# Out projection, memory keys and values, and cross-attention of block 3 in one program block; neighbourhood attention in 32-wide pieces

## What was changed

Three things are changed. First, the two program blocks of block 3 become one, with one stream of split weights for the out projection, the queries and the last projection. Second, the keys and values of the memory are made with plain fp32 matmuls, from weights that are loaded unsplit into a ring of eight 256 KB pieces; the values come out token-major, with no transposes. Third, neighbourhood attention takes each head apart: four score matmuls of 32 rows and 64 columns in place of two on the block-diagonal tile, four value products of 32 columns and 64 queries in place of two of 64 columns and 128, one gating product for a quarter in place of four, and the queries are scaled in place.

```diff
-    def spread_q(self, act, i):
-        act.wait_ge(self.q_zeroed, i + 1)
-        for g in range(4):
...
-            self.nc.scalar.activation(out, q, ACT.Copy, scale=NA_D ** -0.5).then_inc(self.q_ready, 1)
+    def scale_q(self, act, i):
+        act.wait_ge(self.taken, self.all_taken - 2)
+        q = self.z[:, i * T:(i + 1) * T]
+        self.nc.scalar.activation(q, q, ACT.Copy, scale=NA_D ** -0.5).then_inc(self.q_ready, 1)
...
-            for p in range(2):
-                rows = slice(64 * p, 64 * p + 64)
-                last = nc.tensor.matmul(core.bank(p), self.qbd[i][rows, r * P:(r + 1) * P], k[rows, s0:s0 + BAND],
+            for g in range(4):
+                rows, to = slice(32 * g, 32 * g + 32), slice(64 * (g % 2), 64 * (g % 2) + 64)
+                q = self.z[rows, i * T + r * COLS_W:i * T + (r + 1) * COLS_W]
+                last = nc.tensor.matmul(core.ps[to, g // 2 * BANK:(g // 2 + 1) * BANK], q, k[rows, s0:s0 + BAND],
                                         start=True, stop=True)
...
             for c in range(BAND // P):
-                for p in range(2):
-                    vt = v[:, (first + c) * P + 64 * p:(first + c) * P + 64 * p + 64]
-                    at = (n % 2) * T + p * BAND + c * P
-                    last = nc.tensor.matmul(core.ps[64 * p:64 * p + 64, 4 * BANK + r * P:4 * BANK + (r + 1) * P],
-                                            vt, pT[:, at:at + P], start=(c == 0), stop=(c == BAND // P - 1))
+                for g in range(4):
+                    vt = v[:, (first + c) * P + 32 * g:(first + c) * P + 32 * g + 32]
+                    at = (n % 2) * T + g // 2 * BAND + c * P + g % 2 * COLS_W
+                    last = nc.tensor.matmul(core.ps[32 * g:32 * g + 32, out:out + COLS_W], vt, pT[:, at:at + COLS_W],
+                                            start=(c == 0), stop=(c == BAND // P - 1))
...
-def out_and_memory(core, a, gain_mem, mix, post, kT, v_tok):
+def memory_and_cross_attention(core, a, gain_mem, mix, posts, kT, v_tok, later):
...
+            def keys(j):
...
+                for r in range(2):
+                    w = piece(2 * j + r)
+                    for k in range(4):
+                        at = (4 * r + k) * MEM
+                        last = nc.tensor.matmul(core.bank(5 + 2 * (j % 2), MEM), w[:, k * P:(k + 1) * P], memT[:, at:at + MEM],
+                                                start=(r == 0 and k == 0), stop=(r == 1 and k == 3))
+                    last.then_inc(kv_used, 1)
+            def values(k):
...
+                for r in range(2):
+                    w = piece(2 * KT + 2 * k + r)
                     for m in range(2):
+                        at = k * MEM + m * P
+                        last = nc.tensor.matmul(core.bank(2 * m + r), memT[:, at:at + P], w[:, :], start=(k == 0), stop=(k == KT - 1))
+                    last.then_inc(kv_used, 1)
...
-                else:
-                    pe.wait_ge(mem_low, 1)
-                    st.product(pe, core.bank(t % 4, MEM), mem, t, MEM, 0, MEM)
...
+            keys(0)
+            pe.wait_ge(post.y_rstd, 1)
+            post.total(pe, 1, 4)
+            for j in range(1, KT):
+                keys(j)
+            for k in range(KT):
+                values(k)
+                if k == 5:
+                    post.next_total(pe, 6)
             for t in range(KT):
...
+                st.product(pe, core.bank(Q_BANKS[t % 3], T), h, Q + t, ready=post.next_made if t == 0 else None, before=KT)
```

More of the change, by code:

```diff
@@ L1867, in divide, with gate @@
                 nc.vector.tensor_scalar(s, s, col[:, c + 4 + p:c + 5 + p], None, ALU.mult).then_inc(self.p_ready, 1)
-        def gate(quarter, g):
-            i, b = divmod(quarter, 4)
+        def gate(quarter):
             dve.wait_ge(self.pv_done, 4 * quarter + 4)
[L1873 to L1876, removed]
+            part = mix[:, quarter * 256:(quarter + 1) * 256]
+            nc.vector.tensor_tensor(part, core.bank(4 + quarter % 4, 256, quarter // 4 * 256), part, ALU.mult) \
+                .then_inc(self.out_gated, 1)
         soft(0)
@@ L1881, in vector @@
             divide(n)
[L1882 to L1885, removed]
+            if n % 4 == 1 and n > 4:
+                gate(n // 4 - 1)
+        gate(N // 4 - 1)
 MIX_COLUMNS = dict(q=0, k=1, na_v=2, a=3, b=4, pool=5, u=6, v=7, na_gate=8, conv_gate=9, pool_gate=10, sg_gate=11)
@@ L2333, in vector @@
             dve.sem_inc(self.conv_gated, 1)
-        for i in range(2):
-            vector.memset(self.na.qbd[i], 0.0).then_inc(self.na.q_zeroed, 1)
         evict(22)
@@ L3197, in output_and_third_mixers @@
             sb, WindowAndHgrn(core, a["w_in_3"][0], c_in, g, mix3, Folded(core, g["final_g_2"], core.eps6, core.eps6)))
-def out_and_memory(core, a, gain_mem, mix, post, kT, v_tok):
+def memory_and_cross_attention(core, a, gain_mem, mix, posts, kT, v_tok, later):
     nc, h = core.nc, core.h
[L3206 to L3210, removed]
+    w_out, w_k, w_v, w_q, w_o = a["w_out_3"][0], a["ca_wk_3"][0], a["ca_wv_3"][0], a["ca_wq_3"][0], a["ca_wo_3"][0]
+    OUT, Q, O, TILES = 0, 2 * KT, 3 * KT, 5 * KT
+    PIECES, RING = 4 * KT, 8
+    GROUPS = 8
+    N = 4 * GROUPS
+    post, after = posts
+    st = Stream(core, Arena(core, "om", (TAIL, TOP)), [KT] * TILES, lambda t: (2, 1) if t < Q else (1, 1))
+    ring = [core.at(f"kv_raw{n}", [P, BANK], B_HI + (n + n // 4 * 8) * BANK * 4) for n in range(RING)]
+    stage, memT = core.at("mem_stage", [P, 2 * D], B_HI + 8 * KT * MEM), core.at("memT", [P, KT * MEM], B_HI + 4 * KT * MEM)
+    sb = Arena(core, "ca", (B_HI, B_HI + 4 * KT * MEM), (B_HI + 4 * KT * MEM, B_HI + 8 * KT * MEM))
+    pT = [sb(f"probsT{n}", [P, 2 * BANK]) for n in range(2)]
+    probs = [sb(f"probs{n}", [P, MEM]) for n in range(2)]
+    col = sb("col", [P, 2 * 4])
@@ L3211, in out_and_memory @@
     mem_sum, mem_r = core.work[:, 3 * T:3 * T + MEM], core.work[:, 3 * T + MEM:3 * T + 2 * MEM]
-    vT = [core.work[:, T + n * BANK:T + (n + 1) * BANK] for n in range(2)]
+    q = mix
+    Q_BANKS = (4, 0, 2)
     signals = ("mix_high", "mix_low", "mem_loaded", "mem_turned", "mem_taken", "mem_squared", "mem_summed", "mem_total",
-               "mem_rstd", "mem_scaled", "mem_high", "mem_low", "kv_taken", "v_turned", "v_ready", "dve_own", "act_own")
-    with core.phase("om", *(Stream.SIGNALS + PostNorm.SIGNALS + signals)) as (block, *got):
+               "mem_rstd", "mem_scaled", *(f"kv_loaded{n}" for n in range(RING)), "kv_used", "k_taken", "v_ready", "x_rstd",
+               "q_taken", "scores_ready", "max_ready", "exp_ready", "p_ready", "p_turned", "pT_ready", "o_done", "o_high",
+               "o_made", "later_loaded", "dve_own", "act_own")
@@ L3216, in out_and_memory @@
+    with core.phase("om", *(Stream.SIGNALS + PostNorm.SIGNALS + tuple(f"ca_{s}" for s in PostNorm.SIGNALS) + signals)) \
+            as (block, *got):
         st.signals(got[:7])
         post.signals(got[7:20])
+        after.signals(got[20:33])
         (mix_high, mix_low, mem_loaded, mem_turned, mem_taken, mem_squared, mem_summed, mem_total,
-         mem_rstd, mem_scaled, mem_high, mem_low, kv_taken, v_turned, v_ready, dve_own, act_own) = got[20:]
+         mem_rstd, mem_scaled, *kv_loaded) = got[33:43 + RING]
+        (kv_used, k_taken, v_ready, x_rstd, q_taken, scores_ready, max_ready, exp_ready, p_ready, p_turned, pT_ready, o_done,
+         o_high, o_made, later_loaded, dve_own, act_own) = got[43 + RING:]
@@ L3331, in _ @@
-        @block.vector
-        def _(dve):
-            own = Chain(dve, dve_own)
-            def low(hf, k):
-                part = post.part(hf, k)
-                dve.wait_ge(mix_high, hf * KT + k + 1)
-                nc.vector.tensor_tensor(h[1][:, part], mix[:, part], h[0][:, part].bitcast(F32), ALU.subtract) \
-                    .then_inc(mix_low, 1)
-            for k in range(KT):
-                low(0, k)
-            for t in range(TILES):
-                hf, m = divmod(t, KT)
-                st.wait_product(dve, t)
-                if hf < 2:
-                    post.take(dve, hf, m, core.bank(t % 4))
-                elif hf == 2:
-                    nc.vector.tensor_copy(kT[:, m * MEM:(m + 1) * MEM], core.bank(t % 4, MEM)).then_inc(kv_taken, 1)
-                else:
-                    if m >= 4:
-                        dve.wait_ge(v_turned, m // 2 - 1)
-                    nc.vector.tensor_copy(vT[m // 2 % 2][:, m % 2 * MEM:(m % 2 + 1) * MEM], core.bank(t % 4, MEM)) \
-                        .then_inc(kv_taken, 1)
-                if t < 4:
-                    low(1, 2 * t)
-                    low(1, 2 * t + 1)
-                if t == 2:
-                    dve.wait_ge(mem_turned, 1)
-                    nc.vector.tensor_copy(memT[:, :], core.bank(4, KT * MEM)).then_inc(mem_taken, 1)
-                if t == 4:
-                    dve.wait_ge(mem_squared, 1)
```

(225 more changed lines are left out.)

110 lines of the change are left out of this document (38 added, 72 removed).

## The program it belongs to

```python
m = jnp.concatenate([attn, rec], axis=-1) @ w_out[l]
x = x + rms_norm_3(m, mix_post_norm[l])
h = rms_norm_3(x, ca_pre_norm[l])
mem_n = rms_norm_3(mem, mem_norm[l])          # 256 memory tokens
q = (h @ wq);  k = (mem_n @ wk);  v = (mem_n @ wv)
s = einsum('bthd,bmhd->bhtm', q, k) * (CA_HEAD_DIM ** -0.5)   # 4 heads of 256
c = einsum('bhtm,bmhd->bthd', softmax(s), v) @ wo
x = x + rms_norm_3(c, ca_post_norm[l])
```

## Baseline

| what | value |
|---|---|
| time, median of 3 | 3401.09 us |
| the profiled execution's own time | 3398.78 us |
| its span | 3397.0 us |
| PE busy | 3231.7 us (95%) |
| DVE busy | 2138.7 us (63%) |
| POOL busy | 1634.1 us (48%) |
| ACT busy | 1261.1 us (37%) |

### Profiler output for the unedited kernel

The page is one execution under the profiler, slowest core; times in us unless marked ns, Lnnn a source line. Parts: engine busy times, 40 slices in busy tenths (PEclk is TensorE's granted clock), DMA queues, the critical chain, the costliest instruction groups (busy, mean ns, idle before and its releaser), DMA issues. The chain is left out here.

```text
span 3397.0 us, 42301 instructions
## 1 busy us (share of the span) xinstructions
PE 3231.7 (95%) x15508; PEld 2570.4 (76%) x15508; DVE 2138.7 (63%) x2693; ACT 1261.1 (37%) x2427; POOL 1634.1 (48%) x1726
## 2 busy tenths in 40 slices
PE   8999999999999999999899999798989799999997
PEld 6777878788888877876686788686857578878776
DVE  5543234866666668846646666566143888788888
ACT  4333133322222243336644644555144522322324
POOL 3222333656665633330152355358204477777884
PEclk9999999999999999999999999899999899999998
DMA  3011111111111111120021011133302211111113
GB/s 102 25 26 32 38 38 56 47 53 53 51 50 50 50 47 44 44 56 16 23 56 26 26 32 32 37 92 108 54 4 75 90 47 53 50 59 46 51 47 143
DMA packets 340033, 172.27 MB, mean 51 GB/s; under 512 B 78336, under 2 KB 333824, under 8 KB 339840
## 3 DMA queue, kind: packets, MB, share of 16 engines
q1 hardware_dynamic: 336496, 161.30, 16.8%
q10 hardware_dynamic: 3344, 8.39, 0.6%
HBM read 161.26 MB, written 8.39 MB: 50 GB/s over the span
## 5 line engine op out<-in xcount | busy, mean ns | idle before, releaser
L463 POOL TENSOR_TENSOR cf_lo<-cf_raw,cf_hi 128x256 fp32r<-128x256 f32 x317 | 315.8, 1015 | 144.4 <-ACT cf_hi L456 143.3
L240 POOL TENSOR_TENSOR ff_lo<-ff_raw,ff_hi 128x256 fp32r<-128x256 f32 x242 | 228.5, 946 | 271.2 <-ACT ff_hi L219 261.9
L456 ACT ACTIVATE cf_hi<-cf_raw 128x256 fp32r<-128x256 f32 x317 | 130.9, 418 | 352.3 <-PE psum_all L502 325.1
L264 PE MATMUL psum_all<-h_hi,ff_hi 128*128 128x512 f32 x576 | 235.5, 409 | 9.7 <-DVE h_lo L706 3.7
L463 POOL TENSOR_TENSOR ff_lo<-ffp_raw,ff_hi 128x256 fp32r<-128x256 f32 x194 | 169.7, 880 | 142.6 <-ACT ff_hi L456 142.5
L264 PE MATMUL psum_all<-h_hi,ff_lo 128*128 128x512 f32 x576 | 226.5, 393 | 0.0
L264 PE MATMUL psum_all<-h_lo,ff_hi 128*128 128x512 f32 x576 | 226.2, 393 | 0.0
L231 POOL CAST ff_hi<-ff_raw 128x256 fp32r<-128x256 f32 x116 | 56.1, 483 | 319.7 <-PE psum_all L264 304.9
L240 POOL TENSOR_TENSOR out_lo<-out_raw,out_hi 128x256 fp32r<-128x256 f32 x120 | 116.1, 971 | 179.5 <-ACT out_hi L219 172.4
L2642 DVE TENSOR_TENSOR x_resid<-x_resid,psum_all 128x1024 f32<-128x1024 f32 x112 | 136.8, 1221 | 93.3 <-PE psum_all L502 92.7
L502 PE MATMUL psum_all<-ff_hidden_hi,ff_hi 128*128 128x512 f32 x480 | 186.8, 389 | 2.7 <-DVEq L2649 2.7
(11 more groups left out here) (538 smaller groups left out, 9396.6 us busy)
## 6 DMA issues: line engine op xcount, KB each, us to landing
ff_raw<-w_in_dram SPq DMA_DIRECT2D x104, 256.0 KB, 2.8
cf_raw<-ffn_w_up_dram SPq DMA_DIRECT2D x88, 256.0 KB, 2.9
cf_raw<-ffn_w_down_dram SPq DMA_DIRECT2D x52, 256.0 KB, 2.7
ffp_raw<-w_up_dram SPq DMA_DIRECT2D x41, 256.0 KB, 2.7
ffp_raw<-w_down_dram SPq DMA_DIRECT2D x41, 256.0 KB, 2.7
out_raw<-w_in_dram SPq DMA_DIRECT2D x32, 256.0 KB, 2.8
ca_raw<-ca_wo_dram SPq DMA_DIRECT2D x32, 256.0 KB, 2.7
ff_raw<-w_up_dram SPq DMA_DIRECT2D x23, 256.0 KB, 2.7
```

Source lines behind the costliest of these rows:

```text
L240: self.nc.gpsimd.tensor_tensor(self.lo[slot][:, :], self.raw[raw][:, at:at + 2 * P], self.hi[slot][:, :].bitcast(F32), ALU.subtract).then_ ...
L264: last = self.nc.tensor.matmul(out[:, n:n + step], wt[slot][:, w], x[:, a], start=(k == 0 and m == 0), stop=(k == self.kts - 1 and m == 2))
L456: self.nc.scalar.activation(hi, self.source(u, c), ACT.Copy).then_inc(self.hi_ready, 1)
L463: self.nc.gpsimd.tensor_tensor(lo, self.source(u, c), hi.bitcast(F32), ALU.subtract).then_inc(self.split_done, 1)
```

## Measured

Faster: a run takes 1.0% less time than it did.

The changed kernel takes 3367.16 us, the median of four runs (3364.72 to 3368.30), where the kernel before took 3401.24, again a median of four. The ratio is 0.9898 (95% interval 0.9881 to 0.9916), 34 us gained.

The account below looks back on a forecast made before the run. TensorE was taken to price block 3's keys and values, in place of POOL, and to run neighbourhood attention without a break. 19 us gained in block 3 less 5 lost in neighbourhood attention made 14 gained: 3387 us, range 3374 to 3402.

Parts of the forecast that it names:

- The price of a value product: Neighbourhood attention: 32 half-length records at a guessed 0.04 us, 1.28 us a step for 1.02, 8 us lost in all.
- the scores in quarters: Neighbourhood attention: scores keep their columns for each quarter of the array, so they should hold at 1.06 us a step.
- The gates: Neighbourhood attention: VectorE's gates, 0.41 us each, become a quarter as many, gaining 2 to 3 us at the stage's end.
- Keys and values in plain fp32: Block 3: TensorE sets the pace instead of POOL; keys 27.4 us, values 27.4, norms' totals about 3: 58 for 75.
- a sum of squares on VectorE: Block 3: VectorE's work on the second half, some 27 us by estimate, stays hidden behind the keys and values.
- The queries: Block 3: they start 17 us earlier and run at a full clock, worth 2 us more: 19 us gained.
- One block for two: Block 3: the 11 us before the queries start, PE busy for 2.7, counted within the 75 us that become 58.
- The way to a slower kernel: Value products: each record keeps 0.064 us whatever its columns, 1 us more a step, 32 in all, ending near 3412 us.

## Looking back

### Why the prediction was right in direction and wrong in size

The kernel became 34 us faster, 3367.2 us for 3401.2, and 14 were forecast. **The main cause of the miss is the value products of neighbourhood attention.** They were forecast to lose 8 us and gave about 14, for four heads' records run side by side on the four column groups of TensorE's array: the products of a step took 0.58 us for 1.02. The whole gain has two causes of nearly equal size. With the neighbourhood change alone the kernel took 3382.2 us, 18.7 under the kernel before; with the block 3 change alone it took 3381.9, 19.0 under it.

**The price of a value product: wrong, and the step that failed.** Before, 16 matmul records of 128 columns took 1.02 us a step, 0.064 each (a record is one instruction in the profile, and a plain fp32 matmul leaves two). The prediction saw that the change makes 32 records of 64 columns, had no shorter record to go by, and took 0.04 us by guess, so 1.28 us for the products and 8 us lost. They took 0.58 us, 0.018 each. The step fell from 3.10 to 2.62 us, and the stage with neighbourhood attention gave 14.3 us where a net loss of 5 was forecast: that is 19 of the 20 us between forecast and time. The mistake was to read 0.064 us as what a record costs. The same trace priced a plain fp32 record of 512 columns, on the whole array, at 0.43 us, which is 0.107 for 128 columns. At 0.064 the two column groups of the old products were already overlapping. The starts of the records bear this out: before, two records start together and the next two 0.109 us later; now four start together and the next four 0.056 us later. Both have 8 such rounds, so 8 x (0.109 - 0.056) = 0.42 us of the 0.44 saved in a step are explained. The prediction's own trace had the first of these numbers.

That this is overlap is shown by the order alone: with the same 32 records of a step ordered head by head, so that a column group follows itself, they took 1.32 us for 0.58, and the kernel 3389.9 us, 22.7 more. A column group still got a record every 0.056 us, but only neighbouring heads overlapped, for about three records. With the value products and their gates in halves again, and all else as changed, the stage was back to within 0.8 us of its old length. So the scores in quarters, whose price the prediction held unchanged (1.06 us, measured 1.02), give next to nothing; that step was right. That run undoes the single gate too; with only the gates made four again the stage was 3.6 us longer, so by the stages some 10 to 11 of the 13.5 us are the shorter products by themselves, and the rest is there only while VectorE keeps up.

The Trainium skill, page "TensorEngine Tiling (Array Packing)", section "Tiling Modes", says that different tiles of the array can load weights and multiply in parallel; the trace agrees, with four heads' records starting within 0.02 us of one another. Its section "Performance Considerations" gives each matmul an overhead of about 60 cycles and warns against a factor from a dimension that is already small. Worked out from that page at 2.4 GHz, 60 cycles are an estimate of 0.025 us a record. Counted over all four groups a record took 0.018 us, below it, but within one group 0.056, above it: the figure is no floor for records on different groups, and no run here tests it within one.

**The gates: small, and the reason incomplete.** The prediction gave the single gating product 2 to 3 us, at the end of the stage. With four gates again the stage was 3.6 us longer, of which 2.3 lie inside the steps and 0.4 behind them: the steps took 2.62 to 2.80 us, since the scores waited for VectorE. VectorE was then busy for 38.8 of 40 us. While the step was 3.10 us, also with four gates, it was busy for 34.4 of 40 us, and TensorE stood still for none of them.

**Keys and values in plain fp32: right.** The prediction had POOL's subtractions set the pace before (59.4 us busy of 64) and TensorE after. TensorE was itself busy for 57.1 of those 64 us, so POOL held it up by 5.3 us only, in 27 short waits; a further 7.6 us were one wait for the first split weights of the queries' block. Plain fp32 took 28.0 us for the keys and 27.8 for the values, forecast 27.4 each. From the first matmul of the keys to the first of the queries the time fell from 75.3 to 60.2 us, 15.1 gained for 17 forecast. The missing 2 are more than covered by one wait of TensorE, 2.7 us, for a sum of squares on VectorE, whose work had been forecast as hidden. The queries took 1.8 us less, at a granted clock of 1.00 for 0.97; 2 were forecast. Up to the attention's scores that makes 17.1 us gained, with 0.2 in the out projection, for 19 forecast.

**One block for two: settled in the stage, not in the time.** With two blocks again TensorE stood 6.4 us between the values and the queries; from the keys to the queries that kernel took 65.8 us, where four kernels with one block took 60.2 each, and the queries took 88.9 us for 87.5. So the merger gives some 7 us and the plain fp32 the remaining 10. The whole kernel took 3368.7 us, 1.6 more, with overlapping intervals; that neither confirms nor refutes the 7.

**The way to a slower kernel** was that each record keeps its 0.064 us, 32 us lost. It did not come: the price goes with the columns, 0.056 us for 64 and 0.109 for 128 in a column group. Even head by head a record took 0.041 on average.

What is left over: of the 32.4 us between the profiled executions 4.2 lie in cross-attention and its projection (187.3 us for 191.6), and another kernel with the full block 3 change took 191.5 there, while the one with the neighbourhood change alone took 187.3. So they are not put down to the change; what sets the one or the other stays open.

### What to carry to other kernels

Price a narrow matmul against the full-array price for its columns, not by the mean of its like in the trace: where the mean is less than that, column groups are already overlapping, and narrower groups may overlap more. Look at the starts of single records to see how many run side by side. Let the groups take turns in the issue order, since the order alone was worth 22.7 us here. And when a step gets shorter on its limiting engine, look again at the next engine's work in it: four gates that had room at 3.10 us a step cost some 2.7 us in all at 2.62. Last, before a difference of a few microseconds between two stages is believed, cut the stage finer and compare parts that had the same granted clock.

### What the runs showed of the hardware that was not expected

- A column group of the array got a plain fp32 record of 64 columns every 0.056 us and one of 128 columns every 0.109, near the full-array price (0.054 and 0.107, from 0.43 us for 512), whatever the other groups did. With four groups taking turns that made 0.018 us a record on average, and with eight records in a row on each group 0.041, for there the next head's records began 0.25 us after the first of the head before, in place of the 0.45 us that its eight take.
- Scores as two matmuls of 64 rows and 128 columns, or as four of 32 rows and 64 columns, took 1.06 and 1.02 us: halving both sides and doubling the number changed little.
- The out projection of block 3 took 94.2 us at a mean granted clock of 0.98 in the changed kernel, and 97.2 at 0.95 in the kernel with block 3 alone changed. Its instructions are the same in both. Where the clock was the same, times repeated closely: the stretch with the keys and values took 60.2 us in four kernels, and the queries 87.5 in five.
